# Squares of tile 1's x moved from GpSimd to ScalarE and VectorE, and GpSimd's first weight loads held until five chunks of x have landed

## The chip, the cores and the metric

One Trainium2 chip, 8 cores, one batch element on each core; the cores do not exchange data. The metric is device microseconds of the slowest core, median of the runs.

## The reference

A decoder layer on x of 8 x 4096 x 1024: a mixer (pooling next to block attention), a cross-attention to a memory of 256 rows, and a convolutional feed-forward layer. The change touches only the root mean square of the first normalisation.

```python
def _rms_norm(x, g):
    xf = x.astype(jnp.float32)
    y = xf * lax.rsqrt(jnp.mean(xf * xf, axis=-1, keepdims=True) + EPS)
    return (y * g.astype(jnp.float32)).astype(x.dtype)

def reference(x, mem, ...):
        h = _rms_norm(x, norm_mix_g[l])
        proj = h @ w_in[l]
        ...                                  # block attention and pooling from proj
        x = x + jnp.concatenate([pool, attn], axis=-1) @ w_out[l]
        h = _rms_norm(x, norm_xattn_g[l])
        m = _rms_norm(mem, norm_mem_g[l])
        x = x + _cross_attention(h, m, w_xq[l], w_xkv[l], xq_norm_g[l], xk_norm_g[l], w_xo[l])
        h = _rms_norm(x, norm_ffn_g[l])
        x = x + _conv_ffn(h, w_up[l], conv_w[l], conv_b[l], w_down[l])
```

## The kernel before

x is kept transposed, in eight tiles of 512 columns; a tile is eight chunks of 128 x 512. Stage i runs the cross-attention and feed-forward layer of tile i together with the first norm, projections and attention of tile a = i + 1, so stage -1 holds only tile 0's mixer and the keys and values of the memory. In each stage GpSimd squares the chunks of tile a + 1's x, which arrive in four slots XS, and adds them into ACC; the last sum goes to SQX, a matmul with ones adds over the partitions, and ScalarE makes the inverse root. In stage -1 three of the eight squares stand between the pieces of the u and pw projections and five at the end, after all attention units, and the matmul over SQX (L918) comes behind them, ahead of the output projection of tile 0. A slot of XS is loaded anew by the sync engine's queue when the square that used it has been added. All weights pass through a ring of five slots WR, loaded by GpSimd's queue, and each is stored once as bf16 in kept_d; the first five loads are issued at the program's start, beside the sync engine's loads of tile 0's x and of the memory.

Of the kernel before, what the change touches and what calls it, by code (L numbers as in the profile page):

```python
# [163 lines left out]
def build_program():  # L164
# [116 lines left out]
    def sem(name):  # L281
        return es.enter_context(nc.semaphore(name))
# [14 lines left out]
    pe_wo, pe_ss, pe_xq, pe_sx, pe_xs, pe_xd, pe_xo, pe_xw, pe_up, pe_dn = (  # L297
        sem(n) for n in ("pe_wo", "pe_ss", "pe_xq", "pe_sx", "pe_xs", "pe_xd", "pe_xo", "pe_xw", "pe_up", "pe_dn"))

    a_sm, a_rm, a_s1, a_rn1, a_sa, a_r2, a_xsb, a_v, a_bias, a_pt = (  # L300
        sem(n) for n in ("a_sm", "a_rm", "a_s1", "a_rn1", "a_sa", "a_r2", "a_xsb", "a_v", "a_bias", "a_pt"))
    a_ss, a_rn, a_sx, a_xr2, a_xpt, a_rden, a_conv, a_tanh = (
        sem(n) for n in ("a_ss", "a_rn", "a_sx", "a_xr2", "a_xpt", "a_rden", "a_conv", "a_tanh"))

    v_init, v_mh, v_mk, v_mv, v_ht1, v_t1, v_t2, v_fin, v_km, v_g, v_bb, v_pl, v_end, v_mix, a_end = (
        sem(n) for n in ("v_init", "v_mh", "v_mk", "v_mv", "v_ht1", "v_t1", "v_t2", "v_fin", "v_km", "v_g", "v_bb",
                         "v_pl", "v_end", "v_mix", "a_end"))
    v_xadd, v_ht, v_xqd, v_xod, v_empty, v_act, v_own = (
        sem(n) for n in ("v_xadd", "v_ht", "v_xqd", "v_xod", "v_empty", "v_act", "v_own"))

    g_add, g_sum, g_mul, g_sq, g_own = (sem(n) for n in ("g_add", "g_sum", "g_mul", "g_sq", "g_own"))

# [57 lines left out]
    def sp_program(sp):  # L370
        sp.dma_start(out=VEC[:], in_=vecs_d).then_inc(ld_sp, 16)

        def stage(a, n):

            if n >= 4:
                if n < 12:
                    sp.wait_ge(g_sq, 8 * (a - 1) + n - 3)
                else:
                    sp.wait_ge(v_ht1, 8 * a + n - 11)
            elif a > 1:  # L380
                sp.wait_ge(v_ht1, 8 * (a - 1) + 5 + n)
            sp.dma_start(out=XS[:, n % 4, :], in_=xT[:, n % 8, a * T:(a + 1) * T]).then_inc(ld_xs[n % 4], 16)

        def rope(a):
            sp.dma_start(out=COS, in_=cosT_d[:, a * T:(a + 1) * T]).then_inc(ld_cos, 16)
            sp.dma_start(out=SIN, in_=sinT_d[:, a * T:(a + 1) * T]).then_inc(ld_sin, 16)

        def keys(a, h):
            sp.dma_start(out=KR[0:64, h % 2, 0:(a + 1) * T], in_=keys_d[h, :, 0:(a + 1) * T]).then_inc(ld_k[h % 2], 16)

        def residual(i, oc):
            sp.dma_start(out=XT[:, oc, :], in_=xT[:, oc, i * T:(i + 1) * T]).then_inc(ld_x[oc], 16)

        for oc in range(8):
            residual(0, oc)
        sp.dma_start(out=MTF, in_=memT).then_inc(ld_mem, 16)
        for i in range(-1, NT):
            a = i + 1
            if a < NT:
                if a:  # L400
                    sp.wait_ge(v_pl, 4 * a)
                    sp.wait_ge(v_mix, 4 * a)
                rope(a)
                if a == 1:
                    for n in range(12, 16):
                        stage(a, n)
                for n in range(4):
                    sp.wait_ge(v_fin, 8 * a + n + 1)
                    sp.dma_start(out=keys_d[2 * n:2 * n + 2, :, a * T:(a + 1) * T].rearrange("h d t -> (h d) t"),
                                 in_=KN[:, n, :]).then_inc(st_k, 16)  # L410
                sp.wait_ge(st_k, 64 * (a + 1))
                if a:
                    sp.wait_ge(pe_s, UNIT0[a])
                keys(a, 0)
                keys(a, 1)
                if a == 0:
                    sp.wait_ge(v_fin, 8)
                    sp.dma_start(out=INVC, in_=invc_d).then_inc(ld_sp, 16)
            if a + 1 < NT:
                for n in range(4):  # L420
                    stage(a + 1, n)
            units, entries, order = together(i)
            for what, m in order:
                if what == "scores":
                    kind, h, kt = units[m]
                    if kind == "single" and kt == 4 * a + 3 and h < 6:
                        sp.wait_ge(pe_s, UNIT0[a] + m + 1)
                        keys(a, h + 2)
                elif what == "square":
                    stage(a + 1, m + 4)  # L430
                elif what == "empty" and entries[m][0] == "sqs":
                    stage(a + 1, 12)
                elif what == "ht1" and m < 4:
                    stage(a + 1, 12 + m)
                elif what == "empty" and entries[m][0] == "down":
                    oc = entries[m][1]
                    sp.wait_ge(v_empty, ENTRY0[i] + m + 1)
                    if i + 1 < NT:
                        residual(i + 1, oc)
                    sp.dma_start(out=yT[:, oc, i * T:(i + 1) * T], in_=OST[:, oc % 2, :]).then_inc(st_y[oc % 2], 16)  # L440
        for s in range(2):
            sp.wait_ge(st_y[s], 16 * 4 * NT)


    def pool_program(pool):
# [89 lines left out]
        def square(a, c):  # L535

            pool.wait_ge(ld_xs[c % 4], 16 * ((16 * (a - 1) + c) // 4 + 1))
            x = XS[:, c % 4, :]
            if c == 0:
                pool.tensor_tensor(ACC[:], x, x, op=ALU.mult).then_inc(g_sq, 1)  # L540
                return
            own(pool.tensor_tensor(x, x, x, op=ALU.mult))
            own_wait()
            pool.wait_ge(g_sq, 8 * (a - 1) + c)
            if c < 7:
                pool.tensor_tensor(ACC[:], ACC[:], x, op=ALU.add).then_inc(g_sq, 1)
                return
            if a >= 2:
                pool.wait_ge(pe_sx, 8 * (a - 1))
            else:  # L550
                pool.wait_ge(pe_s1, 8)
            pool.tensor_tensor(SQX[:, 0, :], ACC[:], x, op=ALU.add).then_inc(g_sq, 1)

        for n in range(SLOTS):
            load(n)
        for n in range(2):
# [4 lines left out]
        for i in range(-1, NT):  # L561
            a = i + 1
            middle(i)
            _, entries, order = together(i)
            for what, m in order:
                if what == "empty":
                    kind, g = entries[m]
                    if kind == "u":
                        refill("u", a, g)
                    elif kind == "val":  # L570
                        refill("up", i, g)
                    elif kind == "down":
                        refill("down", i, 2 * g)
                        refill("down", i, 2 * g + 1)
                elif what == "gated":
                    pool.wait_ge(v_empty, ENTRY0[i] + entries.index(("val", m)) + 1)
                    pool.tensor_tensor(VL[m % 2], GA[m % 2], VL[m % 2], op=ALU.mult).then_inc(g_mul, 1)  # L577
                elif what == "sum":
                    sums(i, *m)
                elif what == "square":  # L580
                    square(a + 1, m)


    def pe_program(pe):
# [273 lines left out]
        def stretch(i):  # L858
# [12 lines left out]
            for what, m in order:  # L871
# [42 lines left out]
                elif what == "squares":  # L914
                    pe.wait_ge(v_end, 8 * (a + 1))
                    pe.wait_ge(a_end, 8 * (a + 1))
                    pe.wait_ge(g_sq, 8 * (a + 1))
                    pe.matmul(PSB[B_O], ONES, SQX[:, 0, :], start=True, stop=True).then_inc(pe_s1, 1)  # L918
                elif what == "mm":
                    e, k0, k1 = m  # L920
# [9 lines left out]
                        if k1 == KC:  # L930
                            mm.then_inc(pe_u, 1)
                    elif kind == "sqs":
                        pe.wait_ge(g_sq, 8 * (a + 1))
                        pe.matmul(PSB[bank], ONES, SQX[:, 0, :], start=True, stop=True).then_inc(pe_s1, 1)
                    elif kind == "pw":
                        pe.wait_ge(v_pl, 4 * a + g + 1)
# [38 lines left out]
    def act_program(act):  # L975
# [180 lines left out]
        def stretch(i):  # L1156
# [5 lines left out]
            for what, m in order:  # L1162
# [8 lines left out]
                elif what == "end":  # L1171
                    lo = 64 * (m % 2)
                    act.wait_ge(pe_o, u0 + (m + 1) * (2 * a + 4))
                    if 8 * a + m >= 2:
                        act.wait_ge(v_mix, 4 * a + m // 2)
                    act.activation(DN[lo:lo + 64, :], PSB[B_O][64 - lo:128 - lo, :], AF.Copy).then_inc(a_end, 1)
                elif what == "empty" and entries[m][0] == "sqs":
                    act.wait_ge(pe_s1, 8 + a + 1)
                    act.wait_ge(v_ht1, 8 * (a + 1))
# [25 lines left out]
    def dve_program(dve):  # L1205
# [199 lines left out]
        def stretch(i):  # L1405
# [66 lines left out]
            for what, m in order:  # L1472
# [7 lines left out]
                elif what == "pooled":  # L1480
                    pooled(m)
                elif what == "ht1":
                    first_norm(a + 1, m)
                elif what == "end":
                    lo = 64 * (m % 2)
                    dve.wait_ge(pe_o, u0 + (m + 1) * (2 * a + 4))
                    if m >= 2 and m % 2 == 0:
                        dve.wait_ge(v_mix, 4 * a + m // 2)
                    dve.tensor_copy(OC[lo:lo + 64, :], PSB[B_O][lo:lo + 64, :]).then_inc(v_end, 1)  # L1489
                elif what == "rec":  # L1490
                    x, z = 256 * (m % 2), 256 * (m % 2) + 256
                    if m % 2 == 0:
                        dve.wait_ge(a_end, 8 * a + m + 2)
                    own(dve.reciprocal(DN[:, x:z], DN[:, x:z]))  # L1494
                elif what == "mix":
                    own_wait()
                    dve.wait_ge(v_end, 8 * a + 2 * m + 2)
                    dve.tensor_tensor(MIX[:, 4 + m, :], OC, DN, op=ALU.mult).then_inc(v_mix, 1)
# [95 lines left out]
```

## Time and profile before

| | before |
|---|---|
| time, median (lowest to highest) | 2602.97 us (2601.15 to 2777.96) |
| profiled execution: its own time, its span | 2607.97 us, 2606.9 us |
| PE busy, share of the span | 2268.7 us, 87% |
| DVE, ACT, POOL busy | 1494.3, 1445.8, 855.3 us |
| 0 to 41 us: PE busy, DMA share | 7.22 us, 0.77 |
| 41 to 101 us: PE busy, DMA share | 42.59 us, 0.79 |
| 101 to 162 us: PE busy, DMA share | 34.41 us, 0.61 |
| 162 to 178 us: PE, POOL busy, DMA share | 1.04, 14.11 us, 0.29 |
| 178 to 209 us: PE busy, DMA share | 27.09 us, 0.80 |

Stage -1 runs from the start to about 178 us. PE is TensorE, DVE VectorE, ACT ScalarE, POOL GpSimd, SPq the sync engine's DMA queue. Busy times of a stretch are to be read against its length.

### The profile page before, as it was taken

To read this page: it belongs to the slowest core of one execution; us is meant where nothing else is said; L and a number is where in the kernel's file an instruction comes from. 1 tells how busy PE (TensorE), PEld (TensorE's weight loads), DVE (VectorE), ACT (ScalarE), POOL (GpSimd) and SP (SyncE) were. 2 spreads that over 40 slices of the span, in tenths; PEclk is the share of its full clock that TensorE was granted. 3 is DMA by queue.
4 is the path that set the end of the run, shared out by engine and by line. 5 is a ranking of instruction groups with operands and counts; after the bars stand their busy time and mean duration, and the time that the engine had idled before them with its cause. 6 is when DMAs were issued, how large, how long until landed. Compare 5 with 4: busy or idle time off the path is not lost.

```text
span 2606.9 us, 39870 instructions; the slowest of 8 cores (2588.0 to 2606.9 us)
## 1 busy us (share of the span) xinstructions
PE 2268.7 (87%) x10815; PEld 1024.8 (39%) x10815; DVE 1494.3 (57%) x2661; ACT 1445.8 (55%) x2498; POOL 855.3 (33%) x1081
## 2 busy tenths in 40 slices
PE   4658877788899889988999989999899998999799
PEld 1423333343344434443444434444344443444233
DVE  4455676266765677465764556545565455562384
ACT  3326444166545666366763667646777367783452
POOL 2343463224532254123532144222342223221042
PEclk9879989899999999999999999999999999999999
DMA  7847788833456333643345424454233542226234
GB/s 144 164 124 166 166 188 189 224 126 104 119 149 190 98 117 98 211 133 103 102 142 179 120 90 116 126 174 125 87 108 117 177 117 83 81 77 190 74 122 138
DMA packets 118628, 348.82 MB, mean 134 GB/s; under 512 B 15728, under 2 KB 21616, under 8 KB 117872
## 3 DMA queue, kind: packets, MB, share of 16 engines
q0 software_dynamic: 70496, 254.87, 35.7%
q1 hardware_dynamic: 47920, 91.39, 12.5%
q8 instruction: 100, 1.64, 0.3%
q14 instruction: 112, 0.92, 0.1%
HBM read 329.99 MB, written 48.76 MB: 145 GB/s over the span
## 4 chain that ended last, share of the span: by engine, by line
PE 58%; DVE 12%; issue 10%; DMA 7%; ACT 6%; POOL 5%; DVEq 0%; ACTq 0%; SPq 0%; POOLq 0%
PE dd L594 22%; PE dd L948 10%; PE dd L907 6%; PE dd L887 6%; DMA kept_d<-WR 5%; PE dd L719 4%; DVE SCR L1436 2%; DVE SCR L1494 2%; PE dd L771 2%; PE dd L674 2%; POOL SCR L529 2%; ACT PT L1170 2%; PE dd L892 1%; POOL SCR L577 1%; DVE SCR L1478 1%
## 5 line engine op out<-in xcount | busy, mean ns | idle before, releaser
L594 PE MATMUL dd<-HT,WR 128*128 128x512 bf16 (+1 forms) x3648 | 917.7, 389 | 81.7 <-DVE SCR L1441 68.5
L465 POOL DMA_DIRECT2D WR<-kept_d x448 | 249.6, 557 | 1003.8 <-PE dd L594 391.8
L594 PEld LDWEIGHTS dd<-HT,WR 128*128 128x128 bf16 x3648 | 356.2, 100 | 529.2 <-issue 165.0
L1170 ACT ACTIVATE PT<-dd 128x1024 bf16<-128x1024 f32 (+4 forms) x472 | 384.6, 827 | 175.3 <-PE dd L894 94.3
L1436 DVE SCALAR_TENSOR_TENSOR SCR<-dd,VEC,SCR 128x511 f32<-128x511 f32 x352 | 263.0, 747 | 264.4 <-ACT ZZ L1191 263.4
L577 POOL TENSOR_TENSOR SCR<-SCR 128x512 f32<-128x512 f32 x176 | 225.0, 1278 | 373.7 <-DVE SCR L1441 336.4
L948 PE MATMUL dd<-SCR,WR 128*128 128x512 bf16 x1408 | 328.8, 384 | 19.8 <-DMA WR<-w_dn 17.0
L1190 ACT ACTIVATE SCR<-dd,VEC 128x512 f32<-128x512 f32 x352 | 274.2, 780 | 111.7 <-PE dd L594 107.5
L887 PE MATMUL dd<-QTA,KR 80*128 80x512 bf16 x896 | 272.7, 387 | 52.0 <-ACT PT L1170 30.6
L1439 DVE SCALAR_TENSOR_TENSOR SCR<-dd,VEC,SCR 128x510 f32<-128x510 f32 x352 | 263.5, 749 | 38.2 <-DVE SCR L1436 1.8
L1017 ACT ACTIVATE SCR<-XT 128x512 bf16<-128x512 f32 x128 | 80.8, 631 | 307.8 <-DVE XT L1271 297.6
L1196 ACT ACTIVATE SCR<-SCR 128x512 f32<-128x512 f32 x176 | 111.1, 631 | 201.1 <-DVE SCR L1478 200.1
L1170 ACT ACTIVATE SCR<-dd 128x1024 bf16<-128x1024 f32 (+4 forms) x232 | 180.0, 776 | 70.4 <-PE dd L894 38.8
L948 PEld LDWEIGHTS dd<-SCR,WR 128*128 128x128 bf16 x1408 | 137.4, 98 | 188.4 <-issue 33.1
L907 PE MATMUL dd<-PT,VA 128*128 128x512 bf16 x628 | 191.0, 385 | 5.5 <-DVE SCR L1489 5.3
L1271 DVE TENSOR_TENSOR XT<-dd,XT 128x512 f32<-128x512 f32 x128 | 88.5, 691 | 131.5 <-PE dd L594 72.3
L719 PE MATMUL dd<-HT,WR 128*128 128x512 bf16 x512 | 137.4, 413 | 22.8 <-DVE HT L1264 21.3
L887 PEld LDWEIGHTS dd<-QTA,KR 80*128 80x128 bf16 x896 | 85.0, 99 | 173.9 <-issue 88.9
L1430 DVE TENSOR_TENSOR OST<-dd,XT 128x512 f32<-128x512 f32 x64 | 44.2, 690 | 183.5 <-PE dd L948 168.5
L1478 DVE SCALAR_TENSOR_TENSOR SCR<-SCR 128x512 bf16<-128x512 f32 x176 | 121.6, 691 | 8.9 <-POOL SCR L577 6.7
L771 PE MATMUL dd<-SCR,WR 128*128 128x512 bf16 x512 | 120.9, 379 | 4.8 <-DVE SCR L1345 4.8
L594 PE MATMUL dd<-MIX,WR 128*128 128x512 bf16 x512 | 120.5, 384 | 2.7 <-DMA WR<-kept_d 2.7
(137 smaller groups left out, 2807.2 us busy)
## 6 DMA issues: line engine op xcount, KB each, us to landing
WR<-kept_d POOLq DMA_DIRECT2D x252, 512.0 KB, 4.2
WR<-kept_d POOLq DMA_DIRECT2D x112, 352.0 KB, 4.1
XS<-xT SPq DMA_DIRECT2D x112, 256.0 KB, 5.0
WR<-kept_d POOLq DMA_DIRECT2D x84, 256.0 KB, 3.2
kept_d<-WR POOLq DMA_DIRECT2D x36, 512.0 KB, 8.7
XT<-xT SPq DMA_DIRECT2D x64, 256.0 KB, 6.2
yT<-OST SPq DMA_DIRECT2D x64, 256.0 KB, 6.0
WR<-w_up POOLq DMA_DIRECT2D x22, 512.0 KB, 8.9
```

The source lines that it names most:

```text
L465: pool.dma_start(out=w_slot(n), in_=loads[n][0]).then_inc(ld_w[n % SLOTS], 16)
L577: pool.tensor_tensor(VL[m % 2], GA[m % 2], VL[m % 2], op=ALU.mult).then_inc(g_mul, 1)
L594: mm = pe.matmul(PSB[bank][:, 0:cols], wt[:, k, cc * 128:(cc + 1) * 128], src[:, k, 0:cols], start=(k == 0), stop=(k == KC - 1))
L719: mm = pe.matmul(PSB[2 * (hd % 2) + dc], wt[:, k, dc * 128:(dc + 1) * 128], HT[:, k, :], start=(k == 0), stop=(k == KC - 1))
L771: mm = pe.matmul(PSB[oc % 3], wt[:, k, (oc % 2) * 128:(oc % 2 + 1) * 128], XO[:, k, :], start=(k == 0), stop=(k == KC - 1))
L887: mm = pe.matmul(sd[:, e * T:(e + 1) * T], KR[0:80, h % 2, (kt + e) * 128:(kt + e + 1) * 128], QTA[0:80, h, :], start=True, stop=True)
L907: mm = pe.matmul(PSB[B_O], values_and_ones(kt + e, h), PT3[m % 3][:, e * T:(e + 1) * T], start=(kt + e == 0), stop=False)
L948: mm = pe.matmul(PSB[bank], wt[:, k % 11, :], ACTT[:, k, :], start=(k == 0), stop=(k == NC - 1))
L1170: act.activation(PT3[m % 3][:, q0:end], DD[m % 2][:, q0:end], AF.Exp, scale=0.125).then_inc(a_pt, 1)
L1190: act.activation(dst, pp, AF.Identity, bias=vcol(V_CB + ch), scale=vcol(V_CW + ch * 3 + 2))
L1436: own(dve.scalar_tensor_tensor(A[:, 1:T], pp[:, 0:T - 1], vcol(V_CW + ch * 3 + 1), A[:, 1:T], op0=ALU.mult, op1=ALU.add))
L1439: own(dve.scalar_tensor_tensor(A[:, 2:T], pp[:, 0:T - 2], vcol(V_CW + ch * 3), A[:, 2:T], op0=ALU.mult, op1=ALU.add))
```

## The change

In stage -1 (and only there) ScalarE squares each chunk of tile 1's x in place in XS, and VectorE copies the first into ACC, adds the next six to it and writes the last sum to SQX; the squares keep their places in the order of work. The reloads of XS and the matmul over SQX wait for VectorE's new semaphore. The other stages are as before. At the program's start GpSimd waits until chunk 4 of tile 0's x has landed before it issues the first five weight loads.

```diff
         def stage(a, n):
             if n >= 4:
-                if n < 12:
-                    sp.wait_ge(g_sq, 8 * (a - 1) + n - 3)
+                if n < 12 and a == 1:
+                    sp.wait_ge(v_q1, n - 3)
+                elif n < 12:
+                    sp.wait_ge(g_sq, 8 * (a - 2) + n - 3)
                 else:
                     sp.wait_ge(v_ht1, 8 * a + n - 11)
...
+        pool.wait_ge(ld_x[4], 16)
         for n in range(SLOTS):
             load(n)
         for n in range(2):
...
-                elif what == "square":
+                elif what == "square" and i >= 0:
                     square(a + 1, m)
...
                 elif what == "squares":
                     pe.wait_ge(v_end, 8 * (a + 1))
                     pe.wait_ge(a_end, 8 * (a + 1))
-                    pe.wait_ge(g_sq, 8 * (a + 1))
+                    pe.wait_ge(v_q1, 8)
                     pe.matmul(PSB[B_O], ONES, SQX[:, 0, :], start=True, stop=True).then_inc(pe_s1, 1)
...
+                elif what == "square" and i < 0:
+                    act.wait_ge(ld_xs[m % 4], 16 * (m // 4 + 1))
+                    act.activation(XS[:, m % 4, :], XS[:, m % 4, :], AF.Square).then_inc(a_q1, 1)
...
+                elif what == "square" and i < 0:
+                    dve.wait_ge(a_q1, m + 1)
+                    x = XS[:, m % 4, :]
+                    if m == 0:
+                        dve.tensor_copy(ACC[:], x).then_inc(v_q1, 1)
+                    else:
+                        dve.wait_ge(v_q1, m)
+                        if m == 7:
+                            dve.wait_ge(pe_s1, 8)
+                        dve.tensor_tensor(SQX[:, 0, :] if m == 7 else ACC[:], ACC[:], x, op=ALU.add).then_inc(v_q1, 1)
```

## Rows read from the trace of the kernel before

**Rows 1.** The chain of waits, 0 to 101 us: start, length, what.
```profile
7.89 28.74 DMA SCR<-memT
...
41.05 5.62 PE dd L594 x16
```

**Rows 2.** The timeline, 132 to 178 us: start, length, what, idle before and its releaser.
```profile
132.82 1.21 DVE L1462 SCALAR_TENSOR_TENSOR SCR<-SCR 128x512 bf16<-128x512 f32 x1
...
147.35 0.69 DVE L1462 SCALAR_TENSOR_TENSOR SCR<-SCR 128x512 bf16<-128x512 f32 x1 [4.90 <-POOL SCR L529]
...
162.12 1.04 POOL L542 TENSOR_TENSOR XS<-XS 128x512 f32<-128x512 f32 x1
...
177.54 0.59 PE L918 MATMUL dd<-SQX,CB 128*128 128x512 bf16 x1 [10.96 <-POOL SQX L552]
```

**Rows 3.** The page, parts 5 (a square by ScalarE) and 6 (XS loads).
```profile
L1017 ACT ACTIVATE SCR<-XT 128x512 bf16<-128x512 f32 x128 | 80.8, 631 | 307.8 <-DVE XT L1271 297.6
...
XS<-xT SPq DMA_DIRECT2D x112, 256.0 KB, 5.0
```

More of the change, by code:

```diff
@@ L298, in build_program @@
         sem(n) for n in ("pe_wo", "pe_ss", "pe_xq", "pe_sx", "pe_xs", "pe_xd", "pe_xo", "pe_xw", "pe_up", "pe_dn"))
-    a_sm, a_rm, a_s1, a_rn1, a_sa, a_r2, a_xsb, a_v, a_bias, a_pt = (
-        sem(n) for n in ("a_sm", "a_rm", "a_s1", "a_rn1", "a_sa", "a_r2", "a_xsb", "a_v", "a_bias", "a_pt"))
+    a_sm, a_rm, a_s1, a_q1, a_rn1, a_sa, a_r2, a_xsb, a_v, a_bias, a_pt = (
+        sem(n) for n in ("a_sm", "a_rm", "a_s1", "a_q1", "a_rn1", "a_sa", "a_r2", "a_xsb", "a_v", "a_bias", "a_pt"))
     a_ss, a_rn, a_sx, a_xr2, a_xpt, a_rden, a_conv, a_tanh = (
@@ L307, in build_program @@
                          "v_pl", "v_end", "v_mix", "a_end"))
-    v_xadd, v_ht, v_xqd, v_xod, v_empty, v_act, v_own = (
-        sem(n) for n in ("v_xadd", "v_ht", "v_xqd", "v_xod", "v_empty", "v_act", "v_own"))
+    v_q1, v_xadd, v_ht, v_xqd, v_xod, v_empty, v_act, v_own = (
+        sem(n) for n in ("v_q1", "v_xadd", "v_ht", "v_xqd", "v_xod", "v_empty", "v_act", "v_own"))
     g_add, g_sum, g_mul, g_sq, g_own = (sem(n) for n in ("g_add", "g_sum", "g_mul", "g_sq", "g_own"))
@@ L539, in square @@
             if c == 0:
+                pool.wait_ge(v_q1, 8)
                 pool.tensor_tensor(ACC[:], x, x, op=ALU.mult).then_inc(g_sq, 1)
@@ L543, in square @@
             own_wait()
-            pool.wait_ge(g_sq, 8 * (a - 1) + c)
+            pool.wait_ge(g_sq, 8 * (a - 2) + c)
             if c < 7:
@@ L547, in square @@
                 return
[L548 to L551, printed above, removed]
+            pool.wait_ge(pe_sx, 8 * (a - 1))
             pool.tensor_tensor(SQX[:, 0, :], ACC[:], x, op=ALU.add).then_inc(g_sq, 1)
+        pool.wait_ge(ld_x[4], 16)
         for n in range(SLOTS):
@@ L932, in stretch @@
                     elif kind == "sqs":
-                        pe.wait_ge(g_sq, 8 * (a + 1))
+                        pe.wait_ge(g_sq, 8 * a)
                         pe.matmul(PSB[bank], ONES, SQX[:, 0, :], start=True, stop=True).then_inc(pe_s1, 1)
```

## The prediction

> Only the first 178 us of some 2605 change; the later stages hang on the work before them, so what is won here should arrive at the end nearly whole.
>
> At the start the DMA engines are shared by two queues. TensorE's projections begin at 41.05 us, behind the memory squares, which wait for memT, issued at 7.89 us and landed 28.74 us later [rows 1]. With GpSimd's loads held back, x and memT have the engines alone until five chunks have landed, which I estimate at 12 us (1.3 MB at the 157 GB/s of the first 41 us, begun near 3 us). Half of the traffic then remains, shared as before: memT lands perhaps 4 us earlier. The weights come later, but into some 9 us in which the DMA view shows the engines idle, 37 to 46 us, so I count 4 us.
>
> At the end of stage -1 GpSimd works off six squares from 162.12 us on, and the matmul over SQX starts at 177.54 us after TensorE has idled 10.96 us [rows 2]. ScalarE needs about 0.63 us for a square [rows 3], VectorE some 0.7 us for an addition, in place of GpSimd's 2.5 us. But not all 15 us go: square 2's addition stands behind VectorE's pooling of the last group, near 164 us, and chunks 6 and 7 can be loaded only after additions 2 and 3, each load taking up to 5.0 us [rows 3]. VectorE also has reciprocals and the mix between them. I expect the last sum near 172 us: 5 us won. Pooling took 1.21 us beside GpSimd's squares and 0.69 us without them [rows 2]; with its small followers that gives another 1 to 2 us over the groups.
>
> Sum: 4 + 5 + 1.5 = 10.5 us off 2602.97, or 2592.5 us.
>
> The strongest way to the other side is that the weights held back are missed: the ring of five slots starves the projections and its stores to kept_d run later all through 41 to 101 us, which eats both gains and leaves 2607 us.
>
> Predicted 2592.5 us, range 2583 to 2602; chances 0.01 faster by over 2%, 0.98 within 2%, 0.01 slower by over 2%.

## The result and the profile after

The kernel before was timed anew beside the change.

| | before | after |
|---|---|---|
| time, median (lowest to highest) | 2606.38 us (2598.55 to 2834.5) | 2591.32 us (2587.31 to 2865.68) |
| ratio, 95% interval | | 0.9953 [0.9939, 0.9967] |
| core 1 of the profiled execution, span | 2606.9 us | 2577.4 us |

The ratio is 12.2 us of 2606.38 (by its interval 8.6 to 15.9 us). In the profiled execution of after one die ran late at a lower clock (core 4: 2608.8 us, clock 0.943), so the rows of after are those of core 1, the core whose rows of before are shown above. The 29.5 us between the two spans of core 1 are not what the change is worth: in the one execution of before the cores took 2588.0 to 2606.9 us.

The first view is the DMA view of 0 to 50 us (KB of a load, us from issue to landing). memT was issued at 6.79 us:

```profile
SCR<-memT SPq DMA_DIRECT2D x1, 1024.0 KB, 19.8
```

It landed near 26.6 us; before, at 36.6 us [rows 1]. It has left the chain of waits (the work that ended last, followed back from one instruction to what released it), of which this is 0 to 38 us (start, length, what):

```profile
4.93 6.88 DVE VA L1221
...
12.71 3.47 DVE QTA L1222
...
18.49 0.64 ACT SQX L1012
...
26.35 5.40 DVE HT L1261 x8
31.75 0.14 issue
31.88 5.51 PE dd L595 x16
```

The projections begin at 31.88 us, 41.05 before [rows 1]. The chain now begins with VectorE's memsets, behind which ScalarE's first square starts at 18.49 us; x is there by then, its last chunk having landed at 15.9 us (before: 30.6 us).

The other place is the end of stage -1, here in the timeline (the columns of [rows 2]). The first row is the pooling of group 1, the second that of group 3:

```profile
119.62 0.63 DVE L1466 SCALAR_TENSOR_TENSOR SCR<-SCR 128x512 bf16<-128x512 f32 x1
...
142.38 4.86 POOL L531 TENSOR_TENSOR SCR<-SCR 128x527 f32<-128x527 f32 x4
...
147.41 0.69 DVE L1466 SCALAR_TENSOR_TENSOR SCR<-SCR 128x512 bf16<-128x512 f32 x1 [3.92 <-POOL SCR L531]
...
148.40 1.75 DVE L1508 RECIPROCAL SCR<-SCR 128x256 f32<-128x256 f32 x1
...
150.07 0.63 DVE L1497 TENSOR_TENSOR ACC<-ACC,XS 128x512 f32<-128x512 f32 x1
...
151.40 1.74 DVE L1508 RECIPROCAL SCR<-SCR 128x256 f32<-128x256 f32 x1
153.31 0.69 DVE L1512 TENSOR_TENSOR MIX<-SCR 128x512 bf16<-128x512 f32 x1 [0.17 <-DVE SCR L1508]
...
153.92 3.07 DVE L1497 TENSOR_TENSOR ACC<-ACC,XS 128x512 f32<-128x512 f32 x4
157.59 0.63 ACT L1180 ACTIVATE XS<-XS 128x512 f32<-128x512 f32 x1 [3.44 <-DMA XS<-xT]
158.46 0.69 DVE L1497 TENSOR_TENSOR SQX<-ACC,XS 128x512 bf16<-128x512 f32 x1 [1.46 <-ACT XS L1180]
```

GpSimd's sums of the last group end at 142.38 + 4.86 = 147.24 us and the matmul over SQX starts at 159.30 us: 12.1 us. Before it was 15.4 us, from 162.16, where the sums' last piece ends in the chain of waits, to 177.54 [rows 2]:

```profile
160.90 1.26 POOL SCR L529
```

Over all cores it is 15.4 us on each before and 11.8 to 13.1 us after. In the change the last square waits for its chunk to be loaded, and the load waits for addition 3, which stands behind two reciprocals.

The same marks in all kernels, as the mean over the eight cores of each profiled execution (us from the core's start to the weight load of that matmul). The last two rows are stretches, taken on each core by itself:

| start of | before | loads held alone | squares alone | change | change + GpSimd load | squares earlier |
|---|---|---|---|---|---|---|
| projections | 39.3 | 32.2 | 39.1 | 32.1 | 32.2 | 32.2 |
| attention | 104.0 | 97.5 | 104.1 | 98.2 | 98.4 | 97.4 |
| pw matmul 0 | 119.6 | 112.8 | 118.9 | 112.1 | 113.7 | 112.8 |
| pw matmul 1 | 132.9 | 126.0 | 130.4 | 123.8 | 125.8 | 126.6 |
| pw matmul 2 | 145.8 | 138.8 | 143.6 | 136.8 | 138.9 | 140.1 |
| pw matmul 3 | 163.3 | 156.2 | 158.5 | 151.7 | 154.3 | 154.9 |
| matmul over SQX | 174.8 | 167.8 | 169.1 | 162.5 | 165.7 | 155.3 |
| output projection | 175.2 | 168.1 | 169.4 | 162.8 | 166.1 | 160.1 |
| attention to the matmul over SQX | 70.8 | 70.3 | 65.1 | 64.3 | 67.3 | 57.9 |
| pw matmul 2 to the matmul over SQX | 29.0 | 29.0 | 25.5 | 25.7 | 26.9 | 15.2 |

The cores of one execution differ (the attention of the change begins at 95.3 to 101.6 us), so a difference of 1 or 2 us between two columns of marks can be chance. The stretches scatter less: the standard error of a mean is 0.3 to 0.5 us in the row before the last and at most 0.2 us in the last.

At the matmul over SQX the change is 12.3 us ahead of before (13.5 us over cores 0 to 3 alone), and it ends 12.2 us ahead by the ratio.

### The profile page after: what moved, and what is told of

The parts are those of the page before. It is cut to its first block, busy times and chain, and to the rows that moved or that the text cites. A ratio compares the mean times of both kernels' runs of the same rounds, so it can differ in the third digit from the quotient of the medians.

```text
span 2608.8 us, 39671 instructions; the slowest of 8 cores (2576.9 to 2608.8 us)
## 1 busy us (share of the span) xinstructions
PE 2274.0 (87%) x10607; PEld 1032.3 (40%) x10815; DVE 1499.6 (57%) x2669; ACT 1449.6 (56%) x2506; POOL 840.6 (32%) x1066
## 4 chain that ended last, share of the span: by engine, by line
PE 57%; DVE 14%; issue 10%; DMA 7%; ACT 6%; POOL 5%; DVEq 0%; ACTq 0%; POOLq 0%; another core or an unknown queue 0%; SPq 0%
PE dd L595 21%; PE dd L949 10%; PE dd L888 6%; PE dd L908 6%; DMA kept_d<-WR 5%; PE dd L720 4%; DVE SCR L1440 3%; PE dd L772 2%; DVE SCR L1508 2%; POOL SCR L531 2%; ACT PT L1171 2%; DVE HT L1268 2%; POOL SCR L578 1%; DVE SCR L1482 1%; PE dd L675 1%
## 5 line engine op out<-in xcount | busy, mean ns | idle before, releaser
L949 PE MATMUL dd<-SCR,WR 128*128 128x512 bf16 x1376 | 333.8, 391 | 17.6 <-DMA WR<-w_dn 14.7
L949 PEld LDWEIGHTS dd<-SCR,WR 128*128 128x128 bf16 x1408 | 138.9, 100 | 190.9 <-issue 55.7
L720 PE MATMUL dd<-HT,WR 128*128 128x512 bf16 x501 | 130.8, 401 | 24.2 <-DVE HT L1268 22.5
L772 PE MATMUL dd<-SCR,WR 128*128 128x512 bf16 x503 | 123.2, 386 | 4.8 <-DVE SCR L1349 4.0
```

Source lines behind the costliest of these rows:

```text
L720: mm = pe.matmul(PSB[2 * (hd % 2) + dc], wt[:, k, dc * 128:(dc + 1) * 128], HT[:, k, :], start=(k == 0), stop=(k == KC - 1))
L772: mm = pe.matmul(PSB[oc % 3], wt[:, k, (oc % 2) * 128:(oc % 2 + 1) * 128], XO[:, k, :], start=(k == 0), stop=(k == KC - 1))
L949: mm = pe.matmul(PSB[bank], wt[:, k % 11, :], ACTT[:, k, :], start=(k == 0), stop=(k == NC - 1))
```

## The experiments

**Loads held back alone.** The kernel before with one line more.

```diff
+        pool.wait_ge(ld_x[4], 16)
         for n in range(SLOTS):
             load(n)
```

> The kernel before with the held-back weight loads alone (GpSimd waits for chunk 4 of x); the squares stay on GpSimd. Theory: x and memT get the DMA engines to themselves, TensorE's projections begin some 7 to 9 us earlier than in the kernel before (41 to about 32 us), and about 6 us of that is left when the matmul over SQX starts and at the end: ratio about 0.9977. Rival: the stretch from 41 to 101 us is paced by the stores to kept_d and by weight loads that now come later, so the early start is given back before the attention begins: the matmul over SQX starts where it did (within 2 us) and the ratio is 0.999 to 1.001.

Measured: 2598.59 us, ratio 0.9968 [0.9956, 0.9980], or 8.3 us. By the table the projections begin 7.1 us earlier, the attention 6.5 and the matmul over SQX 7.0 us. The DMA view of its first 50 us, where memT has the landing time of the change or better:

```profile
SCR<-memT SPq DMA_DIRECT2D x1, 1024.0 KB, 16.3
```

The theory holds; the rival, that the late weights give it back, does not.

**Squares alone.** The change without that line.

```diff
-        pool.wait_ge(ld_x[4], 16)
         for n in range(SLOTS):
             load(n)
```

> The change with the squares alone (ScalarE squares, VectorE adds); the weight loads are issued at the start as before. Theory: the projections begin at 41 us as before; the matmul over SQX starts 5 to 6 us earlier than before, some 3.5 us of it behind the last projection and some 2 us from pooling without GpSimd's squares beside it: ratio about 0.9977. Rival: the whole gain of the change comes from the start, and the squares only trade GpSimd's chain for a wait for reloads of XS: ratio 0.999 to 1.001, the matmul less than 2 us earlier.

Measured: ratio 0.9991 [0.9956, 1.0026], which holds both expectations and settles nothing. The table does: the projections and the attention begin where they did before (0.2 and 0.1 us off), pw matmuls 1 and 2 are 2.5 and 2.2 us earlier, and the matmul over SQX is 5.7 us earlier, as the theory had it; the stretch from the attention to it is as much shorter (70.8 to 65.1 us). The two parts add up at this mark: 7.0 + 5.7 = 12.7 us, against 12.3 us together.

**GpSimd's load put back beside the change.** The scratch tile is smaller than a chunk, for want of room.

```diff
                 elif what == "square" and i >= 0:
                     square(a + 1, m)
+                elif what == "square":
+                    for _ in range(4 if m else 2):
+                        own_wait()
+                        own(pool.tensor_tensor(IDLE[:], IDLE[:], IDLE[:], op=ALU.mult))
```

> The change, and beside it GpSimd multiplies a small scratch tile of ones by itself (128x240 f32, four times for each square, two for the first) at the places in its order where it squared before; nobody waits for the tile. So GpSimd's load is back, but not on the path to SQX. Theory: only the pooling beside it gets slower again (1.2 us in place of 0.69 us for its first operation), so 2 to 3 us are lost against the change up to the matmul over SQX: ratio to the kernel before about 0.9965. Rival: the squares gained mainly by taking GpSimd's work off the port that it shares with VectorE; then nearly all of their 5 to 6 us is lost, and the matmul starts 5 us later than in the change: ratio about 0.9977.

Measured: ratio 0.9937 [0.9923, 0.9952]. It overlaps that of the change, so 3 us cannot be read from the end; the expectations of both theories lie outside it. It stands for 16.4 us, where the matmul over SQX was only 9.1 us ahead of before: the end does not follow that mark to a few us, and why stays open. The table shows the loss: 2.0 us at pw matmul 1, 3.2 us at the matmul over SQX, near the theory's 2 to 3 and short of the rival's 5; the stretch from the attention on is 3.0 us longer than in the change, the one from pw matmul 2 on 1.2 us. The timeline at the last group's pooling (GpSimd's 24 multiplications, and two operations of VectorE):

```profile
153.86 20.25 POOL L589 TENSOR_TENSOR IDLE<-IDLE 128x240 f32<-128x240 f32 x24
154.07 0.92 DVE L1474 SCALAR_TENSOR_TENSOR SCR<-SCR 128x512 bf16<-128x512 f32 x1 [3.92 <-POOL SCR L532]
154.92 0.55 DVE L1479 TENSOR_TENSOR SCR<-SCR 128x16 f32<-128x16 f32 x1
```

The first took 0.69 us in the change, the second, 16 columns wide, 0.17 us. But the load is lighter than the real one, beside which they took 1.37 and 1.23 us. The three operations of a group's pooling, first start to last end, mean of the cores, took 1.26, 2.58, 1.06 and 3.52 us for groups 0 to 3 before; 1.00, 0.99, 1.06 and 1.06 us in the change; 1.41, 1.46, 1.06 and 1.67 us here. VectorE's additions were slowed too (0.85 to 1.13 us in place of 0.63 to 0.69). So the 3 us are a lower bound for what the real squares had cost VectorE.

**Squares placed earlier.**

```diff
-    every = 4 if i < 0 else 0
+    every = 1 if i < 0 else 0
```

> The change with the eight squares of stage -1 placed behind the first eight pieces of the u and pw projections (one behind each) in place of three behind every fourth piece and five at the end. Theory: what keeps the matmul over SQX back in the change is VectorE's place for squares 2 to 7 behind the pooling of the last group, with the reload of chunk 7 behind addition 3; with them gone the output projection starts some 4 to 6 us earlier still, when the mix is done: ratio to before about 0.993 to 0.994. Rival: VectorE and ScalarE then wait for reloads in the middle of the attention and hold up the exponentials and copies there; what is won at the end is lost before: ratio 0.995 to 0.997.

Measured: ratio 0.9921 [0.9904, 0.9938]; the rival's 0.995 to 0.997 is outside. By the table both things happen: pw matmul 2 comes 3.3 us later than in the change, and the matmul over SQX nevertheless 7.2 us earlier. The output projection, which now waits for the mix, starts 2.7 us earlier, short of the theory's 4 to 6. What held the change back at the end of stage -1 was thus the place of its last squares in the order, with the reload behind it.

## Why the prediction was right, and where its sizes were off

The forecast was 2592.5 us, 10.5 us off; the median came at 2591.32 us and the ratio of 0.9953 [0.9939, 0.9967] is 12.2 us. The main cause is in two parts of about equal weight that add up: TensorE begins tile 0's projections 7.2 us earlier, because x and the memory's rows are no longer loaded against the first weights, and the first stage's last sum of squares comes another 5 to 6 us earlier, because the squares left GpSimd. That the sum came out near is partly luck: the start was put 3 us too low, the tail of the first stage 1.7 us too high. With the loads held back alone the matmul over that last sum was 7.0 us earlier and the kernel took 0.9968 [0.9956, 0.9980] of the time; with the squares alone it was 5.7 us earlier (its time, 0.9991 [0.9956, 1.0026], was too scattered to tell). Nothing later gave it back, 12.3 us at the end of the first stage and 12.2 us (8.6 to 15.9) at the end; how closely the two agree proves little, for with a GpSimd load put back beside the change they were 9.1 and 16.4 us.

**The start, forecast 4 us, worth 7.** The mechanism, loads that no longer share the engines, was right; its size was not, and only one of the two loads that mattered was priced. The forecast took the first loads to run at the 157 GB/s of the kernel before, so that memT, the memory's rows, would land 4 us earlier. The five chunks of x were there when it said (GpSimd's first weight load was issued at 11.5 us, forecast near 12), but with the sync engine's queue almost alone the same engines had moved more by then. This is the window of 3 to 11.5 us on core 1 before (length; busy time of TensorE, its weight loads, VectorE, ScalarE, GpSimd; granted clock; DMA share; GB/s):

```profile
3.00:11.50 8.50, 0.00 (x0) 0.00 (x0) 6.24 (x1) 0.00 (x0) 1.90 (x4) 1.00 0.97 177
```

and this the same window of the kernel after:

```profile
3.00:11.50 8.50, 0.00 (x0) 0.00 (x0) 6.57 (x1) 0.00 (x0) 0.00 (x0) 1.00 1.01 260
```

260 in place of 177 GB/s at about the same share of busy engines. The sync engine's queue moved 2.04 MB in place of 0.90 in this window, GpSimd's 0.16 (its load of constants) in place of 0.61; at the forecast's 157 GB/s both together would have moved 1.33 MB. memT landed at 26.6 in place of 36.6 us.

The load without a price of its own is x. Before, its last chunk landed at 30.6 us, and the first norm, which the projections also wait for, ended at 33.74 + 5.39 = 39.13 us on that core:

```profile
33.74 5.39 DVE L1257 SCALAR_TENSOR_TENSOR HT<-XT,VEC,R 128x512 bf16<-128x512 f32 x8 [16.35 <-ACT R L983]
```

So an earlier memT alone could have won at most 1.9 us of the 41.05; the rest came from x, whose last chunk landed 14.8 us earlier. The next limit then decided: VectorE's memsets hold ScalarE's squares of tile 0 until 18.5 us, and behind those squares and the first norm the projections begin at 31.9 us on that core. By then memT was no longer the limit: with the loads held back alone it landed at 22.8 us, 3.8 us sooner than in the change, and the projections began at 32.1 us. No run moved the memsets. The Trainium skill, "DMA: Bandwidth & Descriptors", section "Queues, rings and completion order", says that each DMA engine takes turns between its queues packet by packet; the trace agrees in that the two queues took 52 and 46% of the engines' time in this window before, and that the sync engine's loads came sooner once the other queue was almost empty; it shows beyond it that the total rose. That the turns go by packets no run here shows.

**The weights are not missed, as forecast.** The feared way to 2607 us was that the projections starve on weights that come later. In the change the first four weights had landed by 29.6 us, ahead of the projections at 31.9. With the loads held back alone the attention still began 6.5 of the 7.1 us earlier. After the early start the chain of waits runs over the same stores of weights as before. Of the kernel before:

```profile
47.79 7.52 DMA kept_d<-WR
...
56.41 9.65 DMA kept_d<-WR
...
67.16 6.30 DMA kept_d<-WR
```

Of the kernel after:

```profile
38.52 7.85 DMA kept_d<-WR
...
47.47 6.77 DMA kept_d<-WR
...
55.33 6.84 DMA kept_d<-WR
```

They begin 9 to 12 us earlier. They hang on the ring's slots, which TensorE frees, so they move with the projections.

**The squares, forecast 5 + 1.5 us, worth 5.7.** The sum of 6.5 us was near, and its 5 us for the tail, the way from the last group's sums to the matmul over the squares, too large. It was 15.4 us before and 12.1 us after, 3.3 us and not 5. The forecast had seen that the reload of the last chunk, chunk 7, waits for addition 3, and named the reciprocals and the mix, but put no price on them: two reciprocals of 1.75 us stand before addition 3, which began 6.5 us after the pooling had. The reload itself, put at up to 5.0 us (that figure is a median), took 2.8 us. Placing the squares earlier showed this limit directly: the matmul came 7.2 us sooner still, and the output projection 2.7 us, after 3.3 us had been lost in the attention.

**Pooling without GpSimd beside it, forecast 1 to 2 us, worth about 2.** Pooling is three VectorE operations for each of four groups. On the path were groups 0 and 1: 1.26 + 2.58 us before, 1.00 + 0.99 us after, 1.9 us in all. Group 3's pooling fell most, from 3.52 to 1.06 us, but before it ran beside GpSimd's squares and was not what the matmul waited for. After the change it stands in VectorE's order ahead of the additions, so its speed counts there, inside the 12.1 us of the tail. A row of before shows how it was held up (timeline):

```profile
163.36 1.46 POOL L546 TENSOR_TENSOR ACC<-ACC,XS 128x512 f32<-128x512 f32 x1 [0.20 <-POOL XS L542]
163.63 1.23 DVE L1467 TENSOR_TENSOR SCR<-SCR 128x16 f32<-128x16 f32 x1
```

An addition of 16 columns, 0.17 us elsewhere, ended with GpSimd's addition: 164.86 against 164.82 us. The Trainium skill, "SBUF — State Buffer", section "Who interferes with whom", says that a VectorE instruction with two SBUF inputs contends with a GpSimd instruction that reads SBUF, and that the one waits until the other's instruction has ended; these rows agree. Putting a lighter GpSimd load back beside the change cost 3.2 us at the matmul. With the squares alone moved, 2.2 us of the 5.7 had been won at the matmul behind group 2's pooling and 3.5 us more by the matmul over the squares (a stretch of 29.0 us before, 25.5 us then). How those 3.5 us divide between the freed pooling and the shorter chain stays open, since the load put back was not as heavy as the squares.

## What to carry to other kernels

At a program's start, ask which loads the first instruction needs and keep the others out of the queues until those have landed; then look what the next limit is; here the chain of waits led to the memsets. When work moves from GpSimd to VectorE, count both its price there and what GpSimd's own accesses had cost VectorE. Place it by the order of the engine that takes it over: here an addition of 0.7 us began over 5 us after the pooling that it stood behind, with two reciprocals between, and a reload had to wait for it.

## What the runs showed of the hardware that was not expected

From 3 to 11.5 us the DMA engines moved 260 GB/s at a share of 1.01, nearly all of it plain f32 of the sync engine's queue, and 177 GB/s at 0.97 while GpSimd's loads of weights, cast to bf16 on the way, ran beside it. Whether the cast, the row length or the mixture of queues makes the difference was not tried.
